# Decoder step on one core: the sample group's memory values computed with the values as stationary operand

**Profiler page.** One profiled execution on the slowest core, in us unless ns is written; L12 is line 12 of the kernel. 1 busy time (PEld: TensorE's weight loads), 2 busy tenths in 40 slices (PEclk: granted clock), 3 DMA queues, 4 the chain that ended last, 5 costly groups with the idle time before them and its releaser, 6 DMA issues. The chain is left out here.

```text
span 3031.3 us, 55947 instructions
## 1 busy us (share of the span) xinstructions
PE 2949.8 (97%) x20261; PEld 1800.4 (59%) x20261; DVE 1589.8 (52%) x3547; ACT 1037.7 (34%) x2159; POOL 328.1 (11%) x465
## 2 busy tenths in 40 slices
PE   7999999999999999999999999999899999999999
PEld 4666666755555555555456667666455555555554
DVE  3665655545665555554145656565456555555531
ACT  1333333323434444442023333333234344444410
POOL 1110000001111111110000000000111111111100
PEclk9999999999999999999999999999999999999999
DMA  6000000013212222222520000000421222222322
GB/s 267 31 17 17 17 17 17 14 52 105 52 48 60 55 58 56 61 79 112 193 93 17 17 17 17 17 17 13 121 53 50 54 61 56 57 56 58 102 85 80
DMA packets 192166, 179.57 MB, mean 59 GB/s; under 512 B 93769, under 2 KB 171666, under 8 KB 189842
## 3 DMA queue, kind: packets, MB, share of 16 engines
q1 hardware_dynamic: 190144, 175.18, 18.8%
q10 hardware_dynamic: 1746, 0.81, 0.1%
HBM read 153.41 MB, written 22.50 MB: 58 GB/s over the span
## 5 line engine op out<-in xcount | busy, mean ns | idle before, releaser
L1299 DVE TENSOR_REDUCE w_in<-w_in 128x8 f32<-128x512 f32 x512 | 351.4, 686 | 551.0 <-ACT w_in L806 547.5
L1797 PE MATMUL ps<-w_uk,region 128*128 128x512 f32 x1248 | 587.7, 598 | 1.1
L1411 PE MATMUL ps<-w_in,xT 128*128 128x256 f32 (+9 forms) x1952 | 546.9, 434 | 2.9 <-DVE xT L925 2.9
L1411 PEld LDWEIGHTS ps<-w_in,xT 128*128 128x128 f32 (+1 forms) x1952 | 352.9, 185 | 157.0 <-issue 74.3
L806 ACT ACTIVATE w_in<-ps 128x512 f32<-128x512 f32 x512 | 305.7, 597 | 211.0 <-PE ps L1797 195.0
L1797 PE MATMUL ps<-w_uk,xT 128*128 128x512 f32 x800 | 376.7, 598 | 0.8 <-ACT w_in L806 0.3
L1797 PEld LDWEIGHTS ps<-w_uk,region 128*128 128x128 f32 x1248 | 216.6, 191 | 191.9 <-issue 191.0
L537 POOL TENSOR_TENSOR rs<-us,mhalf 128x1 f32<-128x1 f32 (+4 forms) x132 | 130.9, 991 | 1414.3 <-DVE us L965 757.8
L1797 PEld LDWEIGHTS ps<-w_uk,xT 128*128 128x128 f32 x800 | 139.3, 192 | 125.0 <-issue 125.0
L1784 PEld LDWEIGHTS ps<-ident,region 128*128 128x128 f32 x960 | 116.2, 141 | 108.5 <-issue 108.1
L785 ACT COPY region<-ps 128x512 f32<-128x512 f32 x156 | 91.3, 585 | 259.9 <-PE ps L1784 258.6
(11 more groups left out here) (390 smaller groups left out, 3889.9 us busy)
## 6 DMA issues: line engine op xcount, KB each, us to landing
region<-in_cache_ckv SPq DMA_DIRECT2D x480, 128.0 KB, 2.0
w_in<-in_w_in SPq DMA_DIRECT2D x16, 1240.0 KB, 11.6
mix_rows<-xn SPq DMA_DIRECT2D x16, 512.0 KB, 2.9
region<-in_cache_kpe SPq DMA_DIRECT2D x512, 16.0 KB, 1.7
region<-in_w_out SPq DMA_DIRECT2D x8, 1024.0 KB
xt<-in_x_prompt SPq DMA_DIRECT2D x11, 512.0 KB, 4.0
xt<-x_mid SPq DMA_DIRECT2D x11, 512.0 KB, 4.2
region<-in_w_mem_kv SPq DMA_DIRECT2D x2, 2048.0 KB, 24.2
```

The costliest lines, as they stand in the source:

```text
L1299: tell(dve.tensor_reduce(pst[:, 0, j * H:j * H + H], heads(sqb[:, j % 2, :], H), X, ALU.add), s.pkn_red, np_)
L1411: ins = mm(out, xT[:, k, 0:T], w_in[:, k, c0:c0 + w], start=k == 0, stop=k == KD - 1)
L1797: ins = mm(ps[:, 2 + j % 2, :], page[:, o_:o_ + P], w_uk[:, c, :], start=c == 0, stop=c == 1)
```

**Starting point.**

- times of three runs: 3033.12, 3030.11, 3030.18 us
- median: 3030.18 us
- the profiled execution's own time: 3033.12 us
- its span: 3031.3 us
- granted TensorE clock: 0.992
- TensorE (PE) busy: 2949.8 us, 97%
- weight loads (PEld) busy: 1800.4 us, 59%
- VectorE (DVE) busy: 1589.8 us, 52%
- ScalarE (ACT) busy: 1037.7 us, 34%
- GpSimd (POOL) busy: 328.1 us, 11%
- 1090 to 1140 us, around the changed steps of layer 0: PE 49.95, DVE 26.94, ACT 22.13 us of 50.00; granted clock 1.00
- 2580 to 2630 us, the same in layer 1: PE 49.97, DVE 27.59, ACT 21.38 us of 50.00; granted clock 1.00

**Task.**

```python
MEM_HEADS = 4
MEM_HEAD_DIM = 64
N_MEM = 256
DEC_BATCH = 8
DEC_SEQ = 8

def _mem_attn(q, mk, mv):
    sc = jnp.einsum('blhd,bnhd->bhln', q, mk).astype(jnp.float32) * MEM_SCALE
    p = jax.nn.softmax(sc, axis=-1).astype(mv.dtype)
    return jnp.einsum('bhln,bnhd->blhd', p, mv)

# in _merge: mem_o (b, L, 256) is scaled by silu(gate_mem) and goes into the output projection
mix = jnp.concatenate([jax.nn.silu(gate_mla) * mla_o,
                       jax.nn.silu(gate_gla) * gla_o,
                       jax.nn.silu(gate_mem) * mem_o], axis=-1)
return x + mix @ w_out
```

**Patch.** The product of probabilities and values changes its operands' roles. Before, a 32-column slice of the transposed probabilities is the stationary operand and the values of one sequence (128 x 256) move, for two halves, two chunks of memory rows and four sequences: 16 matmuls. After, a 128x128 block of values (two heads) is stationary and the 16 probability columns (two heads x 8 tokens) of the sequence move, for two head pairs, eight sequences and two chunks: 32 matmuls. The result stands as (head dimension, token), and VectorE takes the matching heads from it with four copies of 64 partitions x 64 elements into `smoT`, in place of one copy of 128 x 512. Eight selection matmuls with `sel` become two transposes, and the copy that builds `sel` goes.

```diff
-        smo = scratch[:, 14848:15360]
-        sel = scratch[:, 18520:18648].rearrange("p (h n) -> p h n", h=MH)
+        smoT = cqT[:, 0:2, 0:TS]
...
-                    if k == 18 and j == 2:
-                        own(cp(sel[:, :, :].rearrange("p h (b n) -> p h b n", b=4), ident[:, :].rearrange("p (b h n) -> p h b n", b=4, h=MH)))
                     if k == 18 and j == 6:
                         dve.wait_ge(s.smo_ps, L + 1)
-                        tell(cp(smo, ps[:, 5, :]), s.smo_evac, L)
+                        for e in range(2):
+                            w = slice(MD * e, MD * e + MD)
+                            for c in range(2):
+                                ins = cp(smoT[w, c, :].rearrange("p (b n) -> p b n", b=DB),
+                                         ps[w, 5, 128 * c:128 * c + 128].rearrange("p (b e n) -> p b e n", b=DB, e=2)[:, :, e, :])
+                                if e * c == 0:
+                                    own(ins)
+                        tell(ins, s.smo_evac, L)
...
                     if k == 18 and j == 4:
                         pe.wait_ge(s.smpT_evac, L + 1)
-                        for g in range(2):
-                            for c in range(2):
-                                for w in range(0, P, 32):
-                                    ins = mm(ps[w:w + 32, 5, NM * g:NM * g + NM], smpT[:, g, c, w:w + 32], smv[:, 4 * g + w // 32, c, :], start=c == 0, stop=c == 1)
+                        for hp in range(2):
+                            for b in range(DB):
+                                for c in range(2):
+                                    o_ = 32 * (b % 4) + 16 * hp
+                                    ins = mm(ps[:, 5, hp * P + 16 * b:hp * P + 16 * b + 16], smv[:, b, c, hp * P:hp * P + P],
+                                             smpT[:, b // 4, c, o_:o_ + 16], start=c == 0, stop=c == 1)
                         ins.then_inc(s.smo_ps, 1)
                     if k == 19 and j == 0:
                         pe.wait_ge(s.smo_evac, L + 1)
-                        for h in range(MH):
-                            for g in range(2):
-                                ins = mm(ps[32 * g:32 * g + 32, 5, MD * h:MD * h + MD], sel[:, h, :], smo[:, NM * g + MD * h:NM * g + MD * h + MD], start=True, stop=True)
+                        for c in range(2):
+                            ins = tp(ps[0:TS, 5, c * P:c * P + P], smoT[:, c, :], ident[:])
                         ins.then_inc(s.smoT_ps, 1)
```

**Forecast.** The prediction took TensorE to bound the sample phase: 5.17 us more for the block less 0.1 us for the selection, net 5.1 us a layer, 3030.2 + 10.1 = 3040.3 us. Predicted 3040 us, range 3035 to 3044.

**After the run.** Slower: a run takes 0.67% more time than it did.

| | before | changed |
|---|---|---|
| times, us | 3030.01 to 3033.12 (4 runs) | 3043.80 to 3054.06 (4 runs) |
| median, us | 3030.14 | 3052.82 |
| span of the profiled execution, us | 3031.3 | 3056.7 |
| its granted TensorE clock | 0.992 | 0.986 |

The changed kernel is slower by 0.7%, a small change that is clear of the noise: ratio 1.0067, 95% interval 1.0049 to 1.0086, about 20 us (22.7 us between the medians). Eleven more executions of it, the profiled one among them, took 3044.8 to 3060.1 us, so it also spreads more.

What follows compares the result with a forecast made beforehand.

Steps and rivals of the forecast that it cites:

- TensorE sets the time there, so its instructions count nearly one for one: Sample phase: TensorE busy 49.95 of 50 us, VectorE mostly waiting, so added or removed matmuls go into the time nearly fully.
- The full-width weight load sets the pace of the new block, about 110 ns a record, however few columns move: Memory-value step: 64 records at 110 ns take 7.04 us in place of 1.87 us, 5.17 us more a layer.
- The rival, that full-width loads would run at 57 ns: Memory-value step takes 3.65 us, the change costs 1.7 us a layer, time 3033.5 us, within 0.2%; chance of same 0.13.
- The selection becomes 0.1 us shorter: Head selection: 16 records in 0.57 us become two transposes, taken as four records in 0.43 to 0.50 us, each layer.
- VectorE costs nothing: One 0.69 us copy becomes four quarter-sized ones and the selector copy goes; VectorE has slack before TensorE asks, so nothing added.
- All of it runs at the clock of the rows that it was priced from: Unstated assumption for all priced TensorE steps: granted clock stays at 1.00; the sum has no term for a clock change.
- The sum: Whole kernel: net 5.1 us a layer, 10.1 us for both, added to 3030.2 us gives 3040.3 us.

**Why the prediction was wrong.**

The prediction was 3040 us with a range of 3035 to 3044; the kernel took 3052.8 us, against 3030.1 before. It went the way that was forecast, and by about twice as much. The main cause is TensorE's clock. The new block of 32 matmuls a layer (64 records, "the block" below) took the granted clock from 1.00 to 0.50, and the rest of the block and the matmuls behind it ran at half the rate. Two profiles of the changed kernel lost 6.8 and 3.4 us a layer to that, on top of the 4.8 us a layer that the new instructions cost at full clock.

**TensorE sets the time there, so its instructions count nearly one for one: right.** From the transposes ahead of the block to the first output projection the kernel before takes 300.7 us. With 64 columns moved behind each weight load in place of 16, and with the block split into four pieces with other matmuls between them, the block ran at full clock and the stage took 305.2 to 305.5 us. That is 4.8 and 4.5 us more, where the matmuls themselves differ by 4.9 and 4.6 us.

**The full-width weight load sets the pace of the new block, about 110 ns a record, however few columns move: right at full clock.** With 64 columns moved behind each load, 64 records took 7.10 us, 111 ns each; with 16 columns in four pieces, 16 records took 1.70 us, 106 ns each; 7.04 us was forecast for the block. The Trainium skill ("TensorE: Matmul & The Clock Gate", LDWEIGHTS (loading the stationary operand)) gives a load as its columns divided by 1.2 in ns, which is 107 ns for 128 and 53 ns for 64 columns. This case agrees at the full clock: 106 to 111 ns with 128 columns, and 57 ns a record for 64-column weights with 8 columns moved in the kernel before. At a granted clock of 0.50 it does not: behind the fall a record of the block took about 210 ns, an estimate from the 11.08 us of the block, of which the first 2.7 us ran at 110 ns a record. The rival, that full-width loads would run at 57 ns, did not come.

**The selection becomes 0.1 us shorter: under-sized, harmless.** The eight selection matmuls took 0.57 us, the two transposes 0.25 us (1139.98 to 1140.23), so 0.32 us less. The prediction took the two transposes for four records; in this trace a transpose leaves one record, and there are two. Block and selection together come to 7.10 - 1.87 - 0.32 = 4.9 us a layer, and the stage of that kernel showed 4.8.

**VectorE costs nothing: right.** In the changed kernel its four copies were over at 1134.5 us, 5.5 us before TensorE asked for them.

**All of it runs at the clock of the rows that it was priced from: this is the step that failed.** It was not said in the prediction, but each of its rows is of a stretch with the granted clock at 1.00, and the sum has no term for a change of the clock. In the changed kernel the clock fell from 1.00 to 0.50 (2.4 to 1.2 GHz) some 2.5 us into the block. The rest of the block then ran at half the rate, 11.08 us in place of 7.1, and so did the matmuls that make keys from the cache pages behind it, 3.56 us for four records in place of 1.72, until some 5 us behind the block. In another profile of the same kernel the fall was shorter, 8.74 us for the block and 3.44 us for the four records. The stage with the block took 312.2 and 308.8 us in these two, where 305.4 is its length without the fall: 6.8 and 3.4 us a layer. The clock was at the lower level for 13.7 and 6.8 us a layer in them, and half of that is the time lost.

**What made the clock fall.** The weight loads with only 16 columns behind each, one after another. Moving 64 columns behind the same loads, as closely packed, left the clock at 1.00 in both layers; so did the 16-column matmuls in four pieces of 1.7 us, with the dense matmuls that make keys between them. A block of the same kind with 32 columns still made it fall, and with two pieces of 3.5 us it fell around the end of the second. Neither the load count nor the busy share explains it: both were the same in the block at 16 and at 64 columns, and the PE column showed 100% in both. Each of these four variants was profiled once, in two layers that agree. The Trainium skill ("TensorE: Matmul & The Clock Gate", What's actually happening) says that the clock is gated by how busy TensorE has recently been, with 1.2 GHz as the idle level. The two levels agree with this case, 0.50 and 1.00 of 2.4 GHz. The trace adds that a TensorE that never stops, but mostly loads weights, can be granted the idle level.

**The sum.** The two profiles of the changed kernel end 3048.2 and 3056.7 us after their start, those of the kernel before 3030.2 and 3031.3 us. The stage with the block accounts for 16.0 of 18.0 us, and for 23.0 of 25.4 us. The new instructions at full clock are 9.5 us of it in both layers, near the 10.1 us forecast; the fall of the clock adds 6.5 and 13.5 us, and it is the larger part of what carried the time past the range. The remaining 2 us or so lie in stages that the change does not touch. Even without the fall the time would have lain just past the upper bound of 3044 us: the two kernels whose block ran at full clock had medians of 3045.5 and 3044.8 us.

**What stays open.** The start of the page phase, the long phase over the cache, has falls of the clock of its own and took 27.5, 29.1 or 30.9 us, in kernels that are the same up to there. The range of the prediction has no term for that; the kernel before took 3029.1 to 3034.9 us in nine further runs. With 64 columns four runs of five lay at 3045 to 3047 us and one at 3038 us, and with the block in two pieces two runs of four took 3061 us, more than any run of the changed kernel; which falls came together in those runs was not profiled. Why the fall in the block is longer in one run than in another was not tried either.

**What to carry to other kernels.**

Swapping the operands so that the larger one is stationary trades moved columns for weight loads: 32 matmuls with 128x128 float32 weights and 16 moving columns took 6.8 us at full clock (four pieces of 1.70 us), and 8.7 and 11.1 us as one block, where 16 matmuls with 32-column weights side by side took 1.87 us, although each streams far fewer columns. Price a block of small-moving matmuls by the columns of its weights, and then ask a second question: does it take the clock down, because then the dense work behind it pays too (1.8 us on four records here). The busy columns do not tell; the granted clock does, and so does the same instruction with two durations. If such a block can't be avoided, put dense matmuls between its pieces; four pieces of 1.7 us kept the clock at 1.00.

**What the runs showed of the hardware.**

- The granted clock fell to 0.50 while both PE and PEld were counted 100% busy, 2.5 us into a block of 64 weight loads with 16 columns moved behind each, and came back some 5 us after dense matmuls had begun again; in another profile it fell 5.3 us into the block and came back 3.4 us behind it.
- Moving 64 columns instead of 16 behind the same loads cost little or nothing in pace (7.10 us for 64 records, 111 ns each, against 106 to 109 ns in the pieces with 16 columns), and the kernel was faster with the useless columns than without them: median 3045.5 against 3052.8 us, and 305.5 against 308.8 and 312.2 us in the stage.
- Stages that the clock leaves alone repeat to 0.1 us between profiles (300.7 and 300.8 us), so a difference of 1.7 us or more in an untouched stage is worth a look at its granted clock.
